# Last norm of a two-block network: gain and transpose per tile during the last projection, the norm's factor applied in token order

## The edit

Each finished tile j is multiplied by the final gains and transposed while TensorE works on tile j + 1, and ScalarE copies it, unnormed, to `out_tok`, which moves to the space of `hx`. The sums of squares are taken with the ones as moving operand (one column), so that they come out with tokens on the partitions, as 128x4. At the end the last tile is transposed and multiplied by the factors, and the other 896 columns are multiplied in place, two token tiles by ScalarE and two by VectorE; four stores follow. The semaphores of two context norms are merged as well.

```diff
-        out_tok = sb("out_tok", [P, LT, D], F32, r_a)
+        out_tok = sb("out_tok", [P, LT, D], F32, r_hx)
...
-            for t in range(LT):
-                sp.wait_ge(out_copied, 2 * t + 2)
+            sp.wait_ge(last_scaled, 1)
+            for t, scaled, count in ((0, act_scaled, 1), (2, dve_scaled, 1), (1, act_scaled, 2), (3, dve_scaled, 2)):
+                sp.wait_ge(scaled, count)
                 sp.dma_start(out[t * P:(t + 1) * P, :], out_tok[:, t, :]).then_inc(out_stored, 16)
...
                 for b, t, k in tiles:
+                    if k == HT // 2:
+                        inside(ct)
...
-            hidden_down_pe(pe, B_SD1, JY["sd1"], sw_l[1], 0, none)
-            norm_pe(pe, nf2, L, bn)
-
-            pe.wait_ge(nf2.lo, nf2.tiles + KT)
+            def out_turn_pe(j):
+                pe.wait_ge(gain_ready, j + 1)
+                if j >= 2:
+                    pe.wait_ge(out_copied, j - 1)
+                for t in range(LT):
+                    ins = nc.tensor.transpose(bw[j % 2][:, t * P:(t + 1) * P], gained[j % 2][:, t * P:(t + 1) * P], ident[:])
+                ins.then_inc(turned_out, 1)
+
+            hidden_down_pe(pe, B_SD1, JY["sd1"], sw_l[1], 0, none, lambda ct: out_turn_pe(ct - 1) if ct else None)
+
+            pe.wait_ge(nf2.summed, nf2.sums + KT - 2)
             for t in range(LT):
-                for half in range(2):
-                    n = 2 * t + half
-                    if n >= 2:
-                        pe.wait_ge(out_copied, n - 1)
-                    for j in range(4):
-                        ins = nc.tensor.transpose(bw[n % 2][:, j * P:(j + 1) * P],
-                                                  res[:, 4 * half + j, t * P:(t + 1) * P], ident[:])
-                    ins.then_inc(turned_out, 1)
+                nc.tensor.matmul(bn[:, t:t + 1], nf2.std[:, t * P:(t + 1) * P], ones[:, :1], start=t == 0, stop=False,
+                                 skip_group_check=True)
+            pe.wait_ge(nf2.sq_ready, nf2.tiles + KT)
+            for t in range(LT):
+                ins = nc.tensor.matmul(bn[:, t:t + 1], nf2.sq[(KT - 1) % 2][:, t * P:(t + 1) * P], ones[:, :1],
+                                       start=False, stop=t == LT - 1, skip_group_check=True)
+            ins.then_inc(tok_sum, 1)
+            out_turn_pe(KT - 1)
...
-            down_act(act, B_SD1, JY["sd1"], [(nf2, None)], none, none)
-            norm_root(act, nf2, L, bn)
-            for n in range(2 * LT):
-                act.wait_ge(turned_out, n + 1)
-                nc.scalar.activation(out_tok[:, n // 2, (n % 2) * L:(n % 2 + 1) * L], bw[n % 2][:], ACT.Copy)\
-                    .then_inc(out_copied, 1)
+            def out_act(j):
+                if j == KT - 1:
+                    return
+                if j >= 2:
+                    act.wait_ge(turned_out, j - 1)
+                nc.scalar.activation(gained[j % 2][:], res[:, j, :], ACT.Copy, scale=col("final2", j)).then_inc(gain_ready, 1)
+                act.wait_ge(turned_out, j + 1)
+                nc.scalar.activation(out_tok[:, :, j * P:(j + 1) * P], bw[j % 2][:].rearrange("p (t n) -> p t n", t=LT),
+                                     ACT.Copy).then_inc(out_copied, 1)
+
+            down_act(act, B_SD1, JY["sd1"], [(nf2, None)], none, out_act)
+            act.wait_ge(tok_sum, 1)
+            nc.scalar.activation(tok_std[:], bn[:, :LT], ACT.Sqrt, scale=1.0 / D, bias=eps_col[:]).then_inc(tok_root, 1)
+            act.wait_ge(tok_rec, 1)
+            act.wait_ge(out_copied, KT - 1)
+            for t in (0, 1):
+                nc.scalar.activation(out_tok[:, t, :D - P], out_tok[:, t, :D - P], ACT.Copy, scale=tok_rstd[:, t:t + 1])\
+                    .then_inc(act_scaled, 1)
...
-            rms_dve(dve, nf2, lambda j: col("final2", j))
+            dve.wait_ge(turned_out, KT - 2)
+            nc.vector.tensor_scalar(gained[(KT - 1) % 2][:], res[:, KT - 1, :], col("final2", KT - 1), None, ALU.mult)\
+                .then_inc(gain_ready, 1)
+            dve.wait_ge(tok_root, 1)
+            nc.vector.reciprocal(tok_rstd[:], tok_std[:]).then_inc(tok_rec, 1)
+            dve.wait_ge(tok_rec, 1)
+            dve.wait_ge(turned_out, KT)
+            nc.vector.tensor_tensor(out_tok[:, :, D - P:], bw[(KT - 1) % 2][:].rearrange("p (t n) -> p t n", t=LT),
+                                    tok_rstd[:].rearrange("p (t o) -> p t o", o=1).to_broadcast([P, LT, P]), ALU.mult)\
+                .then_inc(last_scaled, 1)
+            dve.wait_ge(out_copied, KT - 1)
+            for t in (2, 3):
+                nc.vector.tensor_scalar(out_tok[:, t, :D - P], out_tok[:, t, :D - P], tok_rstd[:, t:t + 1], None, ALU.mult)\
+                    .then_inc(dve_scaled, 1)
```

More of the change, by code:

```diff
@@ L259, in program @@
         cpad = [sb(f"cpad{s}", [P, L + 2], F32, r_a + 44 * KB + 2112 * s) for s in range(2)]
-        out_tok = sb("out_tok", [P, LT, D], F32, r_a)
+        out_tok = sb("out_tok", [P, LT, D], F32, r_hx)
+        gained = [sb(f"gained{s}", [P, L], F32, r_scr + (8 + 2 * s) * KB) for s in range(2)]
+        tok_std = sb("tok_std", [P, LT], F32, r_scr + 6 * KB)
+        tok_rstd = sb("tok_rstd", [P, LT], F32, r_scr + 6 * KB + 64)
         bank = [ctx.enter_context(nc.psum_tensor(f"bank{n}", [P, L], F32)) for n in range(8)]
@@ L314, in program @@
             sem("cpad_zero"), sem("cacc_step"), sem("cy_f"), sem("cy_h"), sem("cy_l"))
-        turned_out, out_copied, out_stored = sem("turned_out"), sem("out_copied"), sem("out_stored")
+        gain_ready, turned_out, out_copied, out_stored = (
+            sem("gain_ready"), sem("turned_out"), sem("out_copied"), sem("out_stored"))
+        tok_sum, tok_root, tok_rec, last_scaled = sem("tok_sum"), sem("tok_root"), sem("tok_rec"), sem("last_scaled")
+        act_scaled, dve_scaled = sem("act_scaled"), sem("dve_scaled")
         class Norm:
@@ L335, in program @@
         n1x, n2, nmx, nffn0, nmix1, nffn1, nf2 = (Norm(shared, (sq, std, std, rstd), n, n) for n in range(7))
-        n1c, nmc = (Norm(norm_sems(f"norm_c{n + 1}"), (c_sq[n], c_std[n], c_std[n], c_rstd[n])) for n in range(2))
+        context = norm_sems("norm_c")
+        n1c, nmc = (Norm(context, (c_sq[n], c_std[n], c_std[n], c_rstd[n]), n, n) for n in range(2))
         nf1 = Norm(norm_sems("norm_f"), (f_sq, f_std, f_root, f_rstd))
@@ L610, in none, with hidden_down_pe @@
             pass
-        def hidden_down_pe(pe, first_block, job0, hid_ready, ready0, beside):
+        def hidden_down_pe(pe, first_block, job0, hid_ready, ready0, beside, inside=none):
             for ct, tiles in down_jobs(first_block):
@@ L920, in _ @@
             norm_pe(pe, nmx, L, bn)
-            pe.wait_ge(nmc.root, 1)
+            pe.wait_ge(nmc.root, nmc.once + 1)
             norm_pe(pe, nf1, L, bank[4])
```

## What the kernel has to compute

```python
hx = hx + g2 * swiglu(fx, ffn_w1[i], ffn_w3[i], ffn_w2[i])   # swiglu ends in (...) @ w2, 2816 -> 1024
...
y = xf * lax.rsqrt(jnp.mean(xf * xf, axis=-1, keepdims=True) + EPS) * gain   # rms_norm(hx, final_norm)
```

## The kernel as it stood

| | before |
|---|---|
| median of three runs | 2470.8 us (2469.25 to 2471.16) |
| profiled execution: its own time, its span | 2470.43 us, 2468.7 us |
| TensorE busy | 2323.0 us (94%) |
| VectorE busy | 1402.4 us (57%) |
| ScalarE busy | 870.8 us (35%) |
| last matmul of the last projection starts | 2444.85 us |
| last copy to `out_tok` ends | 2465.61 us |

### Its profile

The page is one execution under the profiler, slowest core; times in us unless marked ns, Lnnn a source line. Parts: engine busy times, 40 slices in busy tenths (PEclk is TensorE's granted clock), DMA queues, the critical chain, the costliest instruction groups (busy, mean ns, idle before and its releaser), DMA issues.

```text
span 2468.7 us, 29708 instructions
## 1 busy us (share of the span) xinstructions
PE 2323.0 (94%) x10264; PEld 1873.2 (76%) x10264; DVE 1402.4 (57%) x2060; ACT 870.8 (35%) x1160; POOL 162.7 (7%) x96
## 2 busy tenths in 40 slices
PE   7998889989999998999999988999998998999997
PEld 3887678868888776777878766888886886888885
DVE  4546766658999757574555456655524445333322
ACT  4433243235555333332323233444223223443321
POOL 0000000006666000000000000000000000000000
PEclk9999899999999998999999998999999999999999
DMA  6421115622333642323232322666532331333321
GB/s 263 137 77 43 35 39 188 195 69 88 93 99 94 213 129 85 102 89 118 74 109 93 118 68 85 205 190 193 170 94 77 97 98 63 106 98 93 102 94 51
DMA packets 72935, 273.68 MB, mean 111 GB/s; under 512 B 8096, under 2 KB 8480, under 8 KB 71456
## 3 DMA queue, kind: packets, MB, share of 16 engines
q1 hardware_dynamic: 53424, 199.74, 25.7%
q10 hardware_dynamic: 19440, 72.96, 9.2%
HBM read 270.57 MB, written 2.10 MB: 110 GB/s over the span
## 4 chain that ended last, share of the span: by engine, by line
PE 88%; DVE 6%; issue 3%; ACT 2%; DMA 1%; DVEq 0%; POOL 0%; ACTq 0%; SPq 0%
PE bank L397 82%; PE bank L790 1%; PE bank L710 1%; DVE rstd L445 1%; DVE rt L1728 1%; DVE hx_lo L453 1%; PE bank L868 0%; DVE tnorm L460 0%; DVE rstd L1598 0%; ACT w_hi L348 0%; DVE rv_lo L1769 0%; PE bank L428 0%; PE bank L606 0%; PE bank L816 0%; PE bank L430 0%
## 5 line engine op out<-in xcount | busy, mean ns | idle before, releaser
L397 PE MATMUL bank<-hx_hi,w_hi 128*128 128x512 f32 x1792 | 711.7, 397 | 40.1 <-DVE hx_lo L453 35.0
L397 PE MATMUL bank<-hx_lo,w_hi 128*128 128x512 f32 x1792 | 706.3, 394 | 0.0
L397 PE MATMUL bank<-hx_hi,w_lo 128*128 128x512 f32 x1792 | 705.6, 394 | 0.0
L356 DVE TENSOR_TENSOR w_lo<-w_raw,w_hi 128x1024 fp32r<-128x1024 f32 x306 | 374.9, 1226 | 534.1 <-ACT w_hi L348 526.7
L348 ACT ACTIVATE w_hi<-w_raw 128x1024 fp32r<-128x1024 f32 x350 | 369.2, 1056 | 486.6 <-PE bank L397 446.1
L397 PEld LDWEIGHTS bank<-hx_hi,w_hi 128*128 128x128 f32 x1792 | 342.0, 191 | 116.8 <-issue 40.7
L397 PEld LDWEIGHTS bank<-hx_hi,w_lo 128*128 128x128 f32 x1792 | 341.4, 191 | 72.7
L397 PEld LDWEIGHTS bank<-hx_lo,w_hi 128*128 128x128 f32 x1792 | 341.6, 191 | 70.7 <-issue 0.5
L1657 DVE SCALAR_TENSOR_TENSOR bank<-zpad,cols,bank 128x512 f32<-128x512 f32 x352 | 233.8, 751 | 11.2 <-ACT bank L1254 11.2
L397 PE MATMUL bank<-hid_hi,w_hi 128*128 128x512 f32 x528 | 209.3, 396 | 1.5 <-POOL hid_lo L1913 1.5
L397 PE MATMUL bank<-hid_hi,w_lo 128*128 128x512 f32 x528 | 210.6, 399 | 0.0
(11 more groups left out here) (295 smaller groups left out, 2743.8 us busy)
## 6 DMA issues: line engine op xcount, KB each, us to landing
w_raw<-in_wstream SPq DMA_DIRECT2D x350, 512.0 KB, 3.6
ada_raw<-in_ada_nk ACTq DMA_DIRECT2D x128, 512.0 KB, 3.7
ada_w<-in_ada_kn SPq DMA_DIRECT2D x8, 1024.0 KB, 18.5
dec<-in_dec ACTq DMA_DIRECT2D x4, 960.0 KB, 5.2
x_tok<-in_x SPq DMA_DIRECT2D x1, 2048.0 KB, 7.7
out_x<-out_tok SPq DMA_DIRECT2D x4, 512.0 KB, 2.6
crow<-in_crow SPq DMA_DIRECT2D x3, 512.0 KB, 23.2
ctx_tok<-in_ctx SPq DMA_DIRECT2D x1, 1024.0 KB, 9.7
```

Of the source, the lines that this page charges most:

```text
L356: nc.vector.tensor_tensor(w_lo[nb.at % RING][:], w_raw[nb.at % RAW][:], w_hi[nb.at % RING][:].bitcast(F32), ALU.subtract).then_inc(lo_read ...
L397: ins = nc.tensor.matmul(out_ap, s, m, start=first and at == 0, stop=last and at == n - 1)
```

## Timing with the edit

The edit hardly moved the run time (-0.35%).

Over 20 runs of each kernel the median fell from 2471.26 to 2462.8 us; the ratio is 0.9965, with a 95% interval of 0.9956 to 0.9973. Of 2471 us that is 8.6 us less (6.7 to 10.9). The profiled execution took 2463.31 us, with a span of 2461.5 us.

A forecast was written before the change was run, and what follows sets the result against it. TensorE was taken to bound the last projection, then one serial chain for the last norm. The end gains 10.7 us, transposes cost 3.0 us: net 7.7 us less, 2463.1 us, range 2459.8 to 2466.0.

The forecast's parts named there:

- the end would gain 10.7 us: Behind the last projection: shorter norm chain and overlapping stores, the last landing near 2458 us, gain 10.7 us.
- the way to the first store: After the last projection: the first store can be issued near 2450.9 us, not 2461.0.
- The sums in token order: Mean squares after the last projection: end where the old ones did or half a microsecond later, with 16 weight loads.
- 28 transposes inside the projection would cost 3.0 us: Last projection, no TensorE slack: seven groups of four transposes, 0.43 us each group, cost 3.0 us.
- TensorE would not starve: Last projection: each tile is ready about 2 us after its projection, transposes come 7.7 us after, so no TensorE wait.
- Its weight splits stayed ahead: ScalarE in the last projection: waits for transposes before splitting more weights, but three blocks are split ahead.
- the stores would overlap fully and then set the end by their bytes: Final stores: 2.1 MB at 400 GB/s need 5.2 us, plus latency of about 1.5 us.

## Afterwards

### Why the prediction was right, and where its terms were off

The main cause of the gain: before, a serial chain stood between the last product and the first store, a 3.35 us reciprocal, 5.39 us of scalings, then transposes and copies by turns, so that the first store was issued 15.7 us after the projection; with the change it is issued after 5.0 us. The whole end shrank from 23.42 to 11.94 us, 11.48 us, and the 28 transposes moved into the projection cost 3.08 us there. The sum, 8.4 us, is within the measured 8.6 us (6.7 to 10.9; ratio 0.9965); 7.7 us had been predicted.

- That the end would gain 10.7 us: right in kind, 0.8 us too small; it measured 11.48. The mis-sized term is the way to the first store, which the prediction put 5.6 us after the projection's end and which took 5.0. The sums in token order were to end with the old ones or half a microsecond later; 16 weight loads, one every 0.11 us, ended them 3.37 us after the projection, the old four 3.40 us. And the root of four columns took 0.26 us, where that of 128x512 had taken 0.69. The other 0.2 us lie in the stores: 6.92 us from the first issue to the end, put at 7.1.
- That 28 transposes inside the projection would cost 3.0 us, read from four transposes among the products of an earlier projection: right, 3.08 us. With every group done twice the projection grew by another 3.03 us (126.06 to 129.09), so it is TensorE's own time, 0.11 us a transpose, and nothing is paid for breaking into the stream. The Trainium skill's page "TensorE: Matmul & The Clock Gate", section "Part 4: PE-mode transpose", gives about 275 ns for one of 128x128 in bf16 in one kernel's context; by that figure, as an estimate, 28 would cost 7.7 us. The trace agrees on the duration, 272 ns for one record in fp32, but the records overlap: each transpose pushes the stream by 0.11 us, and that is what it pays.
- That TensorE would not starve though ScalarE is held until each group is turned: right. ScalarE waited 28.8 us for the seven groups, 4.1 us each and 6.1 at most, and the projection grew by seven times the transposes' 0.44 us and nothing more. Its weight splits stayed ahead: they still waited 50.2 us in all for TensorE to free a buffer, against 77.2 before.
- That the stores would overlap fully and then set the end by their bytes: right. They ran at about 400 GB/s without a pause, and with two of the four left out the end came 2.53 us sooner, where 1.05 MB at that rate are 2.6 us.
- The prediction did not part the two halves of the change. With the new norm kept and all transposes put behind the projection, the end took 17.76 us and the projection 122.97 us, by these stages 5.7 us less than the kernel before; the timed runs gave 6.8 us less (ratio 0.997, 0.9957 to 0.9984). So the token order is worth 5.7 us and the placement 2.7 us, the small rest of 5.8 us gained at the end and 3.1 us paid. These shares rest on the stages of one profile each, as the timed intervals overlap, and on groups of transposes by feature tile; other groups behind the projection were not tried.

### What to carry to other kernels

A norm's factor that is one number per token commutes with the gain and with the transpose, so everything but the factor can be done before the sum is known; what is left behind the last product is then a few columns, one pass and the stores. Work moved from an idle tail into a stretch that TensorE fills is not free: price it by how far the next products are pushed (start to start), not by the duration of the moved instruction, and compare that with what the same work costs in the tail, where it also waits for copies. When the tail is down to its stores, count their bytes: here 2.1 MB at 400 GB/s are 5.2 of the last 6.9 us, and to shorten them bytes would have to be written earlier, which wasn't tried.

### What was not expected of the hardware

- The same transposes were twice as slow at the lower of TensorE's two clock levels. In the run with all of them behind the projection the granted clock was 0.50 (1.2 GHz) from 2449 to 2452 us; before it fell, TensorE had stood still for 1.44 us and then done the sums and eight transposes at 1.00. The copies that waited for the groups there started 0.85 us apart (2450.39 and 2451.24), 0.21 us a transpose; inside the projection, at a clock of 1.00 (2.4 GHz), a group pushed the stream by 0.44 us, 0.11 a transpose. So part of what the placement saved at the end was time at the lower clock.
- VectorE's pass over 128x896 with one factor per partition took 0.68 us, as long as its sum of two 128x512 tiles (0.68 us; the last tile's combine, with one operand in PSUM, 0.69), while ScalarE's pass over 128x896 took 1.03 us. The Trainium skill's page "VectorE: DVE Perf Modes", section "Mode 2×_2P — use both read ports for one tensor", says that a single-source operation between SBUF operands runs at two elements a cycle even in fp32, and one with two tensors doesn't; the trace agrees in direction, 0.76 ns an element against 1.33. With VectorE taking two of the four token tiles, ScalarE's two passes (1.98 us) were the longer side.
